# Decoder layer on eight cores: query and head-output projections in three fp32r passes, and a first stage in smaller units

**Trace summary.** The page is one execution under the profiler, slowest core; times in us unless marked ns, Lnnn a source line. Parts: engine busy times, 40 slices in busy tenths (PEclk is TensorE's granted clock), DMA queues, the critical chain, the costliest instruction groups (busy, mean ns, idle before and its releaser), DMA issues.

```text
span 300.2 us, 4346 instructions; the slowest of 8 cores (298.3 to 300.2 us)
## 1 busy us (share of the span) xinstructions
PE 279.5 (93%) x1561; PEld 228.7 (76%) x1561; DVE 247.1 (82%) x422; ACT 184.4 (61%) x295; POOL 65.8 (22%) x108
## 2 busy tenths in 40 slices
PE   4875999999999999899999899989999999999992
PEld 1243888889999999899789666448888888988781
DVE  3578998998999567998799977586998998986972
ACT  3553757537773465654778675456687787775830
POOL 8727211003010003866545320100000000000000
PEclk9998899999999999999999999999999999999998
DMA  6999999999999999999999300999999999993001
GB/s 165 314 306 356 304 337 338 334 338 346 338 348 318 324 336 341 348 343 350 338 331 337 131 0 7 329 327 336 337 336 355 330 347 343 347 337 124 0 0 70
DMA packets 14199, 84.40 MB, mean 281 GB/s; under 512 B 1633, under 2 KB 2913, under 8 KB 5218
## 3 DMA queue, kind: packets, MB, share of 16 engines
q1 hardware_dynamic: 14114, 84.13, 83.3%
q0 software_dynamic: 64, 0.01, 0.0%
HBM read 83.60 MB, written 0.52 MB: 280 GB/s over the span
## 4 chain that ended last, share of the span: by engine, by line
PE 66%; DVE 13%; DMA 10%; ACT 4%; POOL 2%; issue 2%; SPq 1%; DVEq 0%; ACTq 0%; POOLq 0%
PE ps L1663 7%; PE ps L1668 7%; PE ps L1664 7%; DMA raw_cmp<-in_m 5%; PE ps L1521 5%; DMA xin<-in_x_ctx 5%; DVE raw L927 4%; PE ps L1494 4%; PE ps L1377 3%; PE ps L1378 3%; PE ps L1382 3%; PE ps L1347 3%; PE ps L1349 3%; PE ps L1348 3%; PE ps L1558 3%
## 5 line engine op out<-in xcount | busy, mean ns | idle before, releaser
L921 DVE TENSOR_TENSOR low<-raw,whi 128x2048 fp32r<-128x2048 f32 (+2 forms) x17 | 37.0, 2174 | 6.9 <-ACT whi L669 6.8
L669 ACT ACTIVATE whi<-raw 128x2048 fp32r<-128x2048 f32 (+2 forms) x17 | 31.0, 1825 | 13.1 <-PE ps L1668 5.5
L1494 PE MATMUL ps<-hown,raw 128*128 128x130 f32 (+1 forms) x224 | 27.3, 276 | 0.0
L819 ACT ACTIVATE pth<-ps 128x512 fp32r<-128x512 f32 (+2 forms) x32 | 17.3, 540 | 15.5 <-PE ps L1558 15.3
L1494 PEld LDWEIGHTS ps<-hown,raw 128*128 128x128 f32 x224 | 26.2, 191 | 0.5
L656 POOL TENSOR_TENSOR rstd_own<-ms_own,half_neg 128x1 f32<-128x1 f32 x3 | 1.6, 545 | 105.9 <-DVE ms_own L1247 105.9
L1663 PE MATMUL ps<-whi,h2hi 128*128 128x512 f32 (+1 forms) x64 | 24.2, 383 | 0.0
L811 ACT ACTIVATE prob<-prob,smin 128x64 f32<-128x64 f32 (+2 forms) x24 | 18.4, 769 | 7.2 <-DVE smin L1176 7.2
L626 POOL TENSOR_SCALAR prob<-prob,wgt 128x64 f32<-128x64 f32 (+2 forms) x24 | 20.7, 872 | 9.0 <-DVE wgt L1190 9.0
L1196 DVE TENSOR_TENSOR ptl<-ps,pth 128x512 fp32r<-128x512 f32 (+2 forms) x32 | 19.7, 619 | 2.8 <-ACT pth L819 2.6
L1664 PE MATMUL ps<-low,h2hi 128*128 128x512 f32 x56 | 21.8, 390 | 0.0
(11 more groups left out here) (253 smaller groups left out, 790.0 us busy)
## 6 DMA issues: line engine op xcount, KB each, us to landing
raw<-in_m SPq DMA_DIRECT2D x22, 1024.0 KB, 21.5
raw<-in_gu SPq DMA_DIRECT2D x14, 1024.0 KB, 16.1
raw<-in_dn SPq DMA_DIRECT2D x7, 1024.0 KB, 15.1
raw_kv<-in_gu SPq DMA_DIRECT2D x6, 1024.0 KB, 13.4
raw<-in_c SPq DMA_DIRECT2D x5, 1024.0 KB, 19.6
xin<-in_x_ctx SPq DMA_DIRECT2D x8, 512.0 KB, 11.3
raw<-in_q SPq DMA_DIRECT2D x2, 1024.0 KB, 17.4
raw<-in_wo SPq DMA_DIRECT2D x2, 1024.0 KB, 27.2
```

Source lines behind the costliest of these rows:

```text
L669: nc.scalar.activation(hi_block(n), raw_block(n), ACT.Copy).then_inc(w_hi, 1)
L921: nc.vector.tensor_tensor(lo_block(n), raw_block(n), hi_block(n).bitcast(F32), ALU.subtract).then_inc(w_lo, 1)
L1494: r = nc.tensor.matmul(dst, w[:, j % 2, k, :], hown[:, k, NCV - width:NCV], start=(k == 0), stop=(k == DT - 1))
```

**Old kernel.**

| | before |
|---|---|
| time, median of 3 runs | 302.56 us (301.75 to 316.49) |
| the profiled execution | 302.02 us, span of the slowest core 300.2 us |
| TensorE busy | 279.5 us (93%) |
| VectorE busy | 247.1 us (82%) |
| ScalarE busy | 184.4 us (61%) |
| GpSimd busy | 65.8 us (22%) |
| DMA moved | 84.40 MB, mean 281 GB/s |
| chain that ended last | PE 66%, DVE 13%, DMA 10%, ACT 4% |

**Reference program.**

```python
h = rmsnorm(x, g_pre_mix) * (1 + sc_m) + sh_m              # (1024, 1024); sc, sh, ga = six parts of silu(c) @ w_mod
u_conv, q, kv, gl = split(h @ w_in)                        # 1536, 512, 768, 24 columns
y_conv = rmsnorm(short_conv_mixer(u_conv), g_conv_out)     # 512 wide
y_attn = rmsnorm(nsa_mixer(q, kv, sigmoid(gl)), g_attn)    # compressed, selected, window branch; 8 heads of 64
y = concatenate([y_conv, y_attn]) @ w_out                  # 1024 -> 1024
x = x + ga_m * rmsnorm(y, g_post_mix)
h = rmsnorm(x, g_pre_ffn) * (1 + sc_f) + sh_f
f = (silu(h @ w_gate) * (h @ w_up)) @ w_down               # width 2816
out = x + ga_f * rmsnorm(f, g_post_ffn)
```

**Patch.** The first stage is cut into units of four or two token tiles, in another order, so that inputs 0 and 1 of tiles 0 to 5 come before tiles 6 and 7; x tiles 6 and 7 are loaded one weight block later, and tile 6 is squared on ScalarE and scaled on GpSimd instead of VectorE. The query projection takes split weights and three fp32r passes, with tokens on the partitions, and is then transposed. The heads' half of the output projection takes split weights and a split activation: ScalarE makes the high parts of w_out in slots 24 and 26, VectorE the low parts in slots 26 and 28, and a low part of each normalised head pair. The feed-forward splits and the modulation steps move by some slots, and the weight stream is reordered around the query and convolution blocks.

```diff
-FIRST = [(k, hf) for k in range(DT) for hf in range(2)]
-X_AFTER = {0: (4, 5, 6, 7)}
+FIRST = [(0, 0, 4), (0, 4, 2), (1, 0, 4), (1, 4, 2), (0, 6, 2), (1, 6, 2)] + [(k, t, 4) for k in range(2, DT) for t in (0, 4)]
+X_AFTER = {0: (4, 5), 1: (6, 7)}
...
-STREAM += [("m25", _i, BLK, "mod") for _i in range(6, 11)] + [("wc1", 1, BLK, "pe")]
-STREAM += [("q", 0, BLK, "pe"), ("q", 1, BLK, "pe"), ("c", 0, BLK, "pe"), ("m25", 11, BLK, "mod"), ("c", 1, BLK, "pe")]
-for _i in range(2, 6):
-    STREAM += [("c", _i, BLK, "pe"), ("m25", 10 + _i, BLK, "mod")]
-STREAM += [("wo", _i, BLK, "pe") for _i in range(4)]
+STREAM += [("m25", _i, BLK, "mod") for _i in range(6, 10)] + [("wc1", 1, BLK, "pe")]
+STREAM += [("q", 0, BLK, "split"), ("q", 1, BLK, "split"), ("m25", 10, BLK, "mod")]
+STREAM += [("c", _i, BLK, "pe") for _i in range(3)] + [("m25", 11, BLK, "mod")]
+for _i in range(3, 6):
+    STREAM += [("c", _i, BLK, "pe"), ("m25", 9 + _i, BLK, "mod")]
+STREAM += [("m25", 15, BLK, "mod")]
+STREAM += [("wo", _i, BLK, ("pe", "split")[_i // 2]) for _i in range(4)]
...
+        put(WSLOTS[i], "XW", 2 + i, 0)
+        put(WSLOTS[i] + 2, "XWL", 2 + i, 0)
...
-XSLOTS, YSLOT = (26, 29), SLOTS - NPI + 1
+WSLOTS, XSLOTS, YSLOT = (24, 26), (28, 30), SLOTS - NPI + 1
-DSLOTS = (-7, -6, -4, -3, -1, 0, 2, 3, 5, 6)
+DSLOTS = (-3, -2, 1, 2, 4, 5, 6, 7, 8, 9)
-MODS_BESIDE = (9, 11, 13, 14, 15, 17, 19, 21, 22)
+MODS_BESIDE = (9, 11, 13, 14, 15, 17, 18, 19, 20)
...
+                elif what == "XWL":
+                    n = AT["wo", u]
+                    dve.wait_ge(w_hi, NTH[n] + 1)
+                    if u == 2:
+                        nc.vector.tensor_tensor(lo_block(n), raw_block(n),
+                                                whi_wo[:, 0:CT, :].rearrange("p k m -> p (k m)").bitcast(F32),
+                                                ALU.subtract).then_inc(w_lo, 1)
...
+                elif what == "O2":
+                    dve.wait_ge(y_ok, u + 1)
+                    nc.vector.scalar_tensor_tensor(y_lo(u), ps[:, B_OT, 0:P], vcol("ga", u), ya[:, u, :].bitcast(F32),
+                                                   ALU.mult, ALU.subtract).then_inc(y_low, 1)
...
-            for j in range(CT):
-                own_tile(item_start(("q", j))[:, 0:P], "q", j, P).then_inc(it_ps, 1)
+            for i in range(2):
+                n = AT["q", i]
+                bank = item_start(("qt", i))[:, 0:2 * P]
+                pe.wait_ge(w_hi, NTH[n] + 1)
+                qwhi, qwlo = (b(n).rearrange("p (k m) -> p k m", k=DT) for b in (hi_block, lo_block))
+                for k in range(DT):
+                    r = nc.tensor.matmul(bank, hhi[:, k, OWN0:], qwhi[:, k, :], start=k == 0, stop=False)
...
+                    nc.tensor.matmul(bank, hlo[:, k, OWN0:], qwhi[:, k, :], start=False, stop=False)
+                pe.wait_ge(w_lo, NTH[n] + 1)
+                for k in range(DT):
+                    r = nc.tensor.matmul(bank, hhi[:, k, OWN0:], qwlo[:, k, :], start=False, stop=k == DT - 1)
+                r.then_inc(it_ps, 1)
...
+            def out_heads(i, tiles):
+                n = AT["wo", i]
+                pe.wait_ge(w_lo, NTH[n] + 1)
+                low_w = lo_block(n).rearrange("p (k m) -> p k m", k=CT)
+                dst = ps[:, B_Y + i - 2, :]
+                for k in tiles:
+                    nc.tensor.matmul(dst, ya[:, k, :], wo_hi(i, k), start=False, stop=False)
+                    nc.tensor.matmul(dst, ya[:, k, :], low_w[:, k, :], start=False, stop=False)
+                pe.wait_ge(y_low, tiles[-1] + 1)
+                for k in tiles:
+                    r = nc.tensor.matmul(dst, y_lo(k), wo_hi(i, k), start=False, stop=k == CT - 1)
...
-                        out_block(2, range(CT - 1))
-                        out_block(3, (0,))
+                        out_heads(2, range(CT - 1))
+                        out_heads(3, (0,))
```

More of the change, by code:

```diff
@@ L52 @@
 A_COLS = 3 * P
-FIRST = [(k, hf) for k in range(DT) for hf in range(2)]
-POS = {kh: n for n, kh in enumerate(FIRST)}
-X_AFTER = {0: (4, 5, 6, 7)}
+FIRST = [(0, 0, 4), (0, 4, 2), (1, 0, 4), (1, 4, 2), (0, 6, 2), (1, 6, 2)] + [(k, t, 4) for k in range(2, DT) for t in (0, 4)]
+NFIRST = len(FIRST)
+OWN_POS = {k: n for n, (k, t, nt) in enumerate(FIRST) if t + nt == TT}
+X_AFTER = {0: (4, 5), 1: (6, 7)}
 KW_EL, V_EL = DT * P, DT * (2 * P + NG)
@@ L113 @@
                                      {AT["kw", 0]: AT["m25", 10], AT["v", 0]: AT["c", 0]})
-S, S_KV = 2, 2
-SPLIT_AT, SPLIT_BEFORE, _nth = places([n for n, use in enumerate(USE) if use == "split"], range(S), {AT["gu", 2]: [S_KV]})
+S, S_KV, S_WO = 2, 2, 3
+SPLIT_AT, SPLIT_BEFORE, _nth = places([n for n, use in enumerate(USE) if use == "split"], range(S), {AT["gu", 2]: [S_KV]},
+                                         {AT["wo", 2]: S_WO, AT["wo", 3]: S_WO})
 M01_STEPS, M25_STEPS = 2, 2
@@ L130 @@
 EARLY = TT - WIN_T
-ITEMS = [("kw", 0), ("kw", 1), ("vt", 0), ("v", TT - 1), ("vs", 0)] + [("v", t) for t in range(EARLY, TT - 1)] + [("q", j) for j in range(CT)]
+ITEMS = [("kw", 0), ("kw", 1), ("vt", 0), ("v", TT - 1), ("vs", 0)] + [("v", t) for t in range(EARLY, TT - 1)] + [("qt", 0), ("qt", 1)] + [("q", j) for j in range(CT)]
 ITEM = {it: n for n, it in enumerate(ITEMS)}
 NITEMS = len(ITEMS)
-HI_NTH = {it: sum(m[0] != "vt" for m in ITEMS[:n + 1]) for n, it in enumerate(ITEMS)}
+HI_NTH = {it: sum(m[0] not in ("vt", "qt") for m in ITEMS[:n + 1]) for n, it in enumerate(ITEMS)}
 VECS = [("c", DT), ("b_sh", DT), ("b_sc", DT), ("b_sh2", DT), ("b_sc2", DT), ("g1", DT), ("g2", DT), ("gc", CT), ("ga", CT), ("cw0", CT),
@@ L220, in attention_order @@
         some("C")
+        if m == -NSB:
+            some("K")
         if 0 <= m < SLOTS:
@@ L335, in build @@
             z1[n] for n in "hhi hlo x1 cm prob pth ptl osb oq ob ya qhi qlo".split())
+        whi_wo, whi_last, yl_last = (z1[n] for n in "whi_wo whi_last yl_last".split())
         cf, xn2, hn2, h2hi, h2lo, sg, aa, ahi, alo, osum = (
@@ L368, in build @@
         B_T = (6, 7)
-        B_ITEM = [(6, 7)[(n - (n > ITEM["vs", 0])) % 2] for n in range(ITEM["q", 1])] + [4, 5, 6]
+        B_ITEM = [(6, 7)[(n - (n > ITEM["vs", 0])) % 2] for n in range(ITEM["q", 0])] + [3, 4, 5, 6]
         B_ITEM[ITEM["vs", 0]] = 0
@@ L448, in place, with wo_hi, y_lo @@
             return kv[:, at - R_KV[0], 0:WIDTH[n]] if at in R_KV else own[:, at * BLK:at * BLK + WIDTH[n]]
+        def wo_hi(i, k):
+            at = CT * (i - 2) + k
+            return whi_wo[:, at, :] if at < 6 else whi_last[:, at - 6, :]
+        def y_lo(k):
+            return yl[:, k, :] if k < CT - 1 else yl_last[:]
         def raw_block(n):
@@ L555, in x_root @@
                     pool.wait_ge(x6_sq, 1)
+                    x_mean(t)
+                    pool.wait_ge(x_ms, t + 1)
                 else:
@@ L586, in _ @@
                 x_root(t)
+                if t == 6:
+                    pool.wait_ge(x_rstd, 7)
+                    pool.wait_ge(xn_ok, 6)
+                    nc.gpsimd.tensor_scalar(xin[:, 6, :], xin[:, 6, :], rstd[:, 6:7], 1.0, ALU.mult, ALU.mult
+                                            ).then_inc(xn_ok, 1)
             pool.wait_ge(vec_in, 16)
@@ L710, in _ @@
             x_square(4)
-            h_chunk(0, 0)
+            h_chunk(0)
             x_square(5)
-            x_square(7)
[L714 to L720, removed]
+            h_chunk(1)
+            a_hi_block(1)
+            act.wait_ge(x_in[6], 16)
+            act.wait_ge(x_sq, 6)
+            nc.scalar.activation(sq_out[:], xin[:, 6, :], ACT.Square, scale=D ** -0.5, accum_out=ss[:, 6:7]
+                                 ).then_inc(x6_sq, 1)
+            h_chunk(2)
+            act.wait_ge(x6_sq, 1)
+            x_square(7)
+            h_chunk(3)
+            a_hi_block(2)
+            for p in range(4, NFIRST):
+                h_chunk(p)
+                if p >= 6 and p % 2 and FIRST[p][0] + 1 < DT:
+                    a_hi_block(FIRST[p][0] + 1)
             act.wait_ge(x_sq, TT - 1)
@@ L785, in _ @@
             for kv in range(2):
+                split_hi(AT["q", kv])
                 act.wait_ge(cmp_ps, kv + 1)
@@ L847, in _ @@
                     nc.scalar.activation(bcv_sb[:], ps[:, B_CV, 0:3 * NCV], ACT.Copy).then_inc(conv_free, 1)
+                elif what == "XW":
+                    n = AT["wo", u]
+                    wait_raw(act, n)
+                    if u == 2:
+                        act.wait_ge(pt_ps, NPI * (NU - 1))
+                        nc.scalar.activation(whi_wo[:, 0:CT, :].rearrange("p k m -> p (k m)"), raw_block(n), ACT.Copy
+                                             ).then_inc(w_hi, 1)
+                    else:
+                        nc.scalar.activation(whi_wo[:, CT:6, :].rearrange("p k m -> p (k m)"), raw_block(n)[:, 0:D],
+                                             ACT.Copy)
+                        nc.scalar.activation(whi_last[:].rearrange("p k m -> p (k m)"), raw_block(n)[:, D:], ACT.Copy
```

(137 more changed lines are left out.)

86 lines of the change are left out of this document (49 added, 37 removed).

**Effect.** The kernel now needs 4.8% more time.

The changed kernel is slower: 1.048 times the time of before, with a 95% interval of 1.045 to 1.051. It takes 315.9 to 317.1 us, the kernel before 301.8 to 302.6. The profiled execution has a span of 314.5 us on the slowest core, core 3, against 300.2 on the same core before; the median over the eight cores is 313.85 against 299.65. In most executions on the chips of the experiments, with the kernel before too, some cores ran at a mean granted clock under 0.94; all times and spans given leave these out, and "median span" is the median over the other cores of the profiled execution.

A forecast was written before the change was run, and what follows sets the result against it. TensorE was taken to bound most of the kernel, VectorE close behind. Gains of 2.5 to 3, 0.5 and 0.7 us, less 1 us for VectorE, were summed to 3 us less: 299.5 us, range 295.8 to 302.9.

The forecast's parts named there:

- First stage: TensorE's gap from unit 0 at 20.62 us to 30.59: two-tile units worth about 4 us fill it, gaining 2.5 to 3 us.
- Query projection: Four tiles' fp32 passes of 7.2 us become 5.5 us of fp32r plus 0.5 of transposes; with added latency, 0.5 us gained.
- Heads' half of the output projection: 2 x 3.44 us becomes 5.5 us on TensorE; only the half behind the last transpose pays, 0.7 us gained.
- The price for VectorE: Two splits of about 2.3 us and three more modulation steps of 1.2 us in the attention cost 1 us.
- the way to the other side: VectorE, made the attention's limit, delays slots holding a split or moved modulation step; kernel about 304 us; slower by over 2%: 0.05.

The follow-up runs named there:

- the single changes: Three runs, each mending one order of the changed kernel: modulation steps earlier, median span 308.25 us; slots of before, 309.65 us; transposes behind units, 312.3 and 312.6 us.

**Why the prediction was wrong.**

I forecast 3 us less and a time between 295.8 and 302.9 us; the kernel became 4.8% slower, about 316.7 us.

**The main cause is order.** In three places the change puts work, in an engine's queue, ahead of what another engine waits for. On TensorE, the transposes of x tiles 6 and 7 stand ahead of a unit that doesn't need them (3.53 us of idle). On VectorE, two modulation steps of 1.3 us stand ahead of the first softmax step (TensorE idles 3.90 us), and two more in slots 8 and 9 ahead of the evacuation of a row sum (2.25 us). With these three orders mended and nothing else changed, the median of the cores' spans fell from 313.85 to 304.35 us, 9.5 of the 14.2 us lost (8.8 over all executions), while VectorE's busy time stayed at 255.4 us. The Trainium skill, page "PSUM — Partial Sum Buffer", section "Engine vs sequencer instructions", says that VectorE's queue is strictly first in, first out, and that matmuls start in program order; the trace agrees: the first softmax step starts at 119.15 us, 6.1 us after its first score product, right behind the steps ahead of it.

**Each of these waits was paid twice.** Behind the three gaps TensorE's granted clock was 0.51, 0.50 and 0.63 for 4.3 to 5.8 us, that is largely at 1.2 GHz: sixteen convolution half passes took 3.52 us instead of 1.81. The stretches behind the second and third gap became 1.22 and 1.64 us longer than before (32.2 us from the first softmax step to the last convolution product, 22.2 us from the first pair's transpose to the convolution's output half); with the two modulation steps moved ahead of the gap, and no half clock, they took 29.9 and 20.6 us, 2.3 and 1.6 us less. Part of the 2.84 us in the first stage is clock too; how much is open, as the kernel before ran below full clock there as well (0.94 from 31 to 37 us, 0.52 in the changed kernel). The Trainium skill, "TensorE: Matmul & The Clock Gate", section "HAM oscillation — how this bites in real kernels", tells of waits for DMA between groups of matmuls, behind which the next group starts at the lower clock; this trace agrees for waits for VectorE, with 0.50 behind 3.9 us of idle. I had counted no clock at all.

**First stage: I counted 2.5 to 3 us of gain from smaller units in the gap; it lost 2.84 us.** I took the units to run in the gap without reading where TensorE's program puts them: behind the transposes of the last x tiles. With those transposes moved behind the units, the units ran in the gap at full clock (4.4 us of work for three), and the stage still took 46.6 to 47.3 us against 45.7 to 46.9 before. So the step failed twice: the filled gap shortened nothing either. TensorE waited 3.5 us for ScalarE and VectorE in the stage, 3.1 before, at other places.

**Query projection: I counted 0.5 us of gain; from the compressed keys to the first score product it took 1.29 us more.** The passes themselves went nearly as forecast (48 of 0.12 us each, 5.8 us in all, for 7.3 in fp32). The path behind them, copy, transpose and splitting, is the term that I had put too low: the first score product starts 3.4 us behind the last pass (a convolution tile fills 1.8 of them), where before it followed at once.

**Heads' half of the output projection: I counted 0.7 us of gain; from the last pair's transpose on TensorE gave 0.36 us, and ahead of it the splits cost 2.42.** The 0.7 was to come behind the last normalisation, but there 3.43 us became 3.40, as the passes wait for the low part of the last pair. I had set two splits of 2.3 us on VectorE against 3.35 us of its idle time, within the 1 us taken off, and put ScalarE's share at nothing. The splits stand in the slots in front of what TensorE waits for. One high part on ScalarE takes 1.9 us ahead of a copy, for which TensorE idles 0.93 us:

```profile
185.24 1.90 ACT L891 ACTIVATE whi_wo<-raw_cmp 128x2048 fp32r<-128x2048 f32 x1
187.04 0.57 ACT L856 ACTIVATE pth<-ps 128x512 fp32r<-128x512 f32 x1
187.51 0.37 ACT L862 ACTIVATE osb<-ps 128x256 f32<-128x256 f32 x1
```

With this half put back to fp32 in the changed kernel, and the feed-forward splits back in their slots, the stretch from the convolution's first output product to the last pair's transpose took 14.46 us instead of 16.86, as before (14.45); with the orders mended first, it was still worth 2.05 us. So idle time counted by the stretch did not absorb the splits.

**The price for VectorE.** I took 1 us off for added work, by comparing sums of idle time per stretch. The step that failed is that comparison: VectorE was even less busy than before from 122 to 171 us, in the attention (39.45 us against 45.40), and with the orders mended its 255.4 us of work fitted a span 9.5 us shorter. What counted was who waited behind each piece. As the way to the other side I named VectorE delaying slots, with 304 us; the kind of cause was near, but it left out the first stage, the clock and the place ahead of the first softmax step, some 13 us too little.

About 2.65 us of the difference are left when the orders are mended and the heads' half is in fp32. They arise between the compressed keys and the last convolution product, a stretch of some 48.6 us before that takes about 3.3 us longer (0.8 us are given back elsewhere); which part of the query path costs them stays open.

**What to carry to other kernels.**

Work that is moved onto an engine with idle time is free only if nothing behind it in that engine's queue is awaited: ask for each moved instruction what stands next in the queue and who waits for it, and compare idle time slot by slot, not by stretch. A filler unit fills a gap only if it stands ahead of what the gap waits for, in the same queue, and even then the idle time may only move, as it did here. Where TensorE is the bound, count with a stretch of half clock behind a new wait such as these, of 2.25 to 3.9 us.

**What was not expected.**

The half clock does not follow every gap of one length. The 2.25 us at the row sum were followed by a granted clock of 0.60 to 0.64 over 4.3 us on all eight cores of the changed kernel. In the run with the two modulation steps moved ahead, the same gap of 2.25 us stood in the same place, and the clock stayed at 1.00 on all six cores compared (core 0, the gap and the stretch behind it):

```profile
153.80:156.00 2.20, 0.00 (x0) 0.01 (x1) 2.17 (x9) 0.54 (x3) 1.50 (x1) 1.00 1.02 339
156.00:160.30 4.30, 4.28 (x34) 4.12 (x35) 4.16 (x14) 2.60 (x7) 2.23 (x5) 1.00 0.98 343
```

Why the two differ stays open. So that run gained 1.6 us at a gap that it did not touch, and the single changes' gains don't add up: 5.6, 4.2 and 1.4 us make 11.2, all three together gave 9.5 (over all executions 4.95, 3.65 and 2.45 make 11.05, together 8.8). The 1.6 us is counted twice in such a sum. The cores of one run differ by up to 4.5 us (305.9 to 310.4), so it is good to a microsecond at best.
